# A hybrid encoder layer on eight cores: stores issued by another engine, and a new order of the products in the second phase

## The diff under test

GpSimd issues the sixteen stores of `ub` in place of SyncE; each spatial product goes between the `u` and the `b` of its pair, with the PSUM ring taken in that order; and in block 0 the conv groups are spread as 0, 2, 2, 2, 2, 2, 3, 3 over the pairs, not 2 for each. ScalarE copies the first windows after the first gate.

```diff
@@ conv_slots @@
         if i == 0:
-            return [0] * 4, [2] * 8
+            return [0] * 4, [0] + [2] * 5 + [3] * 2
@@ the PSUM ring @@
         for c in range(8):
+            P.take(("u", i, c))
             if c:
                 P.take(("sp", i, c - 1))
-            P.take(("u", i, c))
             P.take(("b", i, c))
@@ sync_prog @@
-            def store_yb(i, h):
-                sp.wait_ge(s_sp, 8 * i + 4 * (h + 1))
-                sp.dma_start(out=yb_ap[i, h], in_=ub[:, 4 * h:4 * h + 4, :]).then_inc(st_yb[h], 16)
...
             for i in range(NB):
                 if i >= 1:
-                    store_yb(i - 1, 1)
                     load_hT(i + 1)
...
                 for c in range(8):
                     conv_dmas(("u", i, c))
-                    if c == 4:
-                        store_yb(i, 0)
-            store_yb(NB - 1, 1)
@@ pool_prog @@
+            def store_yb(i, h):
+                po.wait_ge(s_sp, 8 * i + 4 * (h + 1))
+                po.dma_start(out=yb_ap[i, h], in_=ub[:, 4 * h:4 * h + 4, :]).then_inc(st_yb[h], 16)
...
-            for t in range(4 * NB):
-                if 22 <= t < 30 and t % 2 == 0:
-                    cast(wg, 2, ld_wg, t - 22, t - 20)
-                v_rstd(t)
+            for i in range(NB):
+                for t in range(4 * i, 4 * i + 4):
+                    if 22 <= t < 30 and t % 2 == 0:
+                        cast(wg, 2, ld_wg, t - 22, t - 20)
+                    v_rstd(t)
+                store_yb(i, 0)
+                if i < NB - 1:
+                    store_yb(i, 1)
             for t in range(4):
                 c_rstd(t)
+            store_yb(NB - 1, 1)
@@ pe_prog @@
                 for c in range(8):
+                    fm(("u", i, c), wb[:, 0, :, :], i, c)
                     if c:
                         spatial(i, c - 1)
-                    fm(("u", i, c), wb[:, 0, :, :], i, c)
                     fm(("b", i, c), wb[:, 2, :, :], i, c)
@@ act_prog @@
-                if i == 0:
-                    windows(conv_order[0])
                 for c in range(8):
                     n = 8 * i + c
+                    if n == 1:
+                        windows(conv_order[0])
                     windows(slot_after.get(("u", i, c)))
```

## The program it belongs to

```python
h = rms_norm(x, norm_g) * (1.0 + scale) + shift
z = h @ w_in                                  # 1024 -> 6144
a, a_glu, a_gate, u, v, b_gate = split(z)     # six parts of 1024
# group A
a = a * sigmoid(a_glu)
a = depthwise_conv(a, conv_w) + conv_b        # 31 taps
y_a = silu(layer_norm(a)) * silu(a_gate)
# group B, by chunks of 128 positions and 8 heads of 128 channels
v = layer_norm(v)
v = einsum("hpq,bnqhd->bnphd", w_s, v) + b_s  # the spatial product
y_b = u * v * silu(b_gate)
x = rms_norm(x + gate * (concat(y_a, y_b) @ w_out), final_g)
```

## Where the time went without the edit

| | |
|---|---|
| time, median of 3 runs | 1022.55 us (1022.44 to 1023.29) |
| profiled execution: span of the slowest core | 1021.4 us |
| spans of the eight cores | 1014.2 to 1021.4 us |
| PE busy | 975.8 us (96%) |
| DVE / ACT / POOL busy | 547.8 / 417.6 / 110.7 us |
| share of the chain that ended last | PE 90%, DMA 5% |
| mean DMA rate | 200 GB/s |

### One profiled run, no edit

One profiled execution on the slowest core, in us unless ns is written; L12 is line 12 of the kernel. 1 busy time (PEld: TensorE's weight loads), 2 busy tenths in 40 slices (PEclk: granted clock), 3 DMA queues, 4 the chain that ended last, 5 costly groups with the idle time before them and its releaser, 6 DMA issues.

```text
span 1021.4 us, 18049 instructions; the slowest of 8 cores (1014.2 to 1021.4 us)
## 1 busy us (share of the span) xinstructions
PE 975.8 (96%) x5928; PEld 480.4 (47%) x5928; DVE 547.8 (54%) x1050; ACT 417.6 (41%) x719; POOL 110.7 (11%) x188
## 2 busy tenths in 40 slices
PE   0699999999999999999999999999999999999997
PEld 0444444444445555445555554454444444444443
DVE  4644345444336766656676756655453735537243
ACT  2452443443335636444535442145244242442511
POOL 2000101111100000000001000011211202112011
PEclk9889999999999999999999999999999999999998
DMA  8995598788778798988879784445546444564342
GB/s 270 334 315 169 190 252 189 217 240 204 177 208 230 211 249 214 259 265 194 252 181 261 222 214 80 161 140 196 185 143 222 148 165 166 177 202 151 110 145 102
DMA packets 128466, 204.52 MB, mean 200 GB/s; under 512 B 82246, under 2 KB 90438, under 8 KB 121208
## 3 DMA queue, kind: packets, MB, share of 16 engines
q1 hardware_dynamic: 121608, 178.72, 59.0%
q0 software_dynamic: 6768, 24.64, 9.4%
HBM read 160.99 MB, written 50.74 MB: 207 GB/s over the span
## 4 chain that ended last, share of the span: by engine, by line
PE 90%; DMA 5%; DVE 1%; issue 1%; SPq 1%; ACT 1%; POOL 0%; DVEq 0%; POOLq 0%; ACTq 0%
PE ps L778 31%; PE ps L825 22%; PE ps L743 20%; PE ps L875 9%; DMA sb_T<-taps_scratch 3%; PE ps L770 2%; PE ps L724 2%; DMA sb_ada<-w_mod 2%; PE ps L787 1%; PE ps L805 1%; PE ps L711 1%; PE ps L758 1%; DVE sb_accq L1102 0%; SPq L467 0%; ACT sb_hT L925 0%
## 5 line engine op out<-in xcount | busy, mean ns | idle before, releaser
L778 PE MATMUL ps<-sb_hT,sb_wb 128*128 128x512 bf16 x1024 | 233.0, 381 | 0.0
L743 PE MATMUL ps<-sb_wa,sb_hT 128*128 128x512 bf16 x960 | 210.0, 379 | 0.9 <-ACT sb_hT L925 0.9
L778 PEld LDWEIGHTS ps<-sb_hT,sb_wb 128*128 128x128 bf16 x1024 | 97.7, 98 | 107.5 <-issue 2.1
L743 PEld LDWEIGHTS ps<-sb_wa,sb_hT 128*128 128x128 bf16 x960 | 93.3, 98 | 112.2 <-issue 3.0
L825 PE MATMUL ps<-sb_wout,sb_sga 128*128 128x512 bf16 x512 | 120.9, 379 | 0.0
L825 PE MATMUL ps<-sb_wout,sb_ybt 128*128 128x512 bf16 x512 | 120.9, 379 | 0.0
L875 PE MATMUL ps<-sb_wb,sb_hT 128*128 128x512 bf16 x512 | 114.7, 379 | 0.0
L778 PE MATMUL ps<-sb_hT,sb_wg 128*128 128x512 bf16 x512 | 111.8, 379 | 0.0
L1177 DVE SCALAR_TENSOR_TENSOR sb_Gt<-sb_th,ps 128x512 bf16<-128x512 bf16 x64 | 43.7, 686 | 111.4 <-PE ps L743 110.3
L1061 ACT ACTIVATE sb_sgb<-ps 128x512 bf16<-128x512 f32 x64 | 38.2, 597 | 140.4 <-PE ps L778 140.4
L963 ACT ACTIVATE sb_Gp<-sb_Gw 128x336 bf16<-128x336 bf16 x128 | 94.1, 774 | 1.5 <-DMA sb_Gw<-glu_scratch 1.5
(11 more groups left out here) (83 smaller groups left out, 899.9 us busy)
## 6 DMA issues: line engine op xcount, KB each, us to landing
sb_T<-taps_scratch SPq DMA_DIRECT2D x32, 1024.0 KB, 10.2
sb_xt<-x SPq DMA_DIRECT2D x32, 512.0 KB, 9.4
sb_hT<-hT_scratch SPq DMA_DIRECT2D x16, 1024.0 KB, 10.1
sb_xres<-x SPq DMA_DIRECT2D x32, 512.0 KB, 3.7
out<-sb_xres POOLq DMA_DIRECT2D x31, 512.0 KB, 3.2
sb_Gw<-glu_scratch SPq DMA_DIRECT2D x8, 1344.0 KB, 13.5
conv_scratch<-sb_Gw SPq DMA_DIRECT2D x8, 1029.0 KB
sb_ada<-w_first SPq DMA_DIRECT2D x16, 512.0 KB, 18.4
```

What stands on the lines that cost most here:

```text
L743: mm = pe.matmul(ps[:, b, :], lhsT=hT[:, (t // 4) % 2, j, (t % 4) * 128:(t % 4) * 128 + 128], rhs=wa[:, s, j, 512 * u:512 * u + 512], star ...
L778: mm = pe.matmul(ps[:, b, :], lhsT=w[:, j, c * 128:(c + 1) * 128], rhs=hT[:, n % 2, j, :], start=(j == 0), stop=(j == KD - 1))
```

## Timing with the edit

New time over old: 0.9956, so close to no change.

The changed kernel takes 1017.17 us, median of 4 (1016.55 to 1020.80), against 1022.5 us. The ratio is 0.9956, interval 0.9942 to 0.9969: 4.5 us faster by the ratio (3.2 to 5.9) and 5.3 us by the medians.

The account below looks back on a forecast made before the run. The second phase was taken as bound by TensorE, with only its gaps to win: 2.4 us from the product order plus 2.3 us from table waits, 4.7 us off 1022.55, gives 1017.8 us, range 1014.5 to 1022.0.

Parts of the forecast that it names:

- 2.4 us of waits in the product order: Second phase, slowest core: TensorE's waits for the conv's first windows (1.5 us) and normalised v (0.9 us) go.
- 2.3 us of waits for the tap tables: Second phase: with stores on GpSimd, half of 4.5 us of waits for T and a slow pair goes.
- The price after a wait: Pair after the longer T wait: 5.04 us in place of 3.45 us at a lower clock, counted as 1.6 us.
- 1.5 for the first windows: Block 0: without a conv group behind the first pair, windows have about 4 us more, so the 1.5 us wait goes.
- 0.9 for vhat: Spatial product behind u starts about 1.7 us later, against waits of at most 0.6 us; 0.9 us in two waits goes.
- nothing added on the path: Product order and conv groups: the 2.4 us of waits go and the path gets no new cost.
- the term put at nothing: GpSimd has only one small power to compute per v slot, so the stores should not delay it.
- The strongest rival: Stores beside T loads delay two or three tables by 3.4 us each; about 1027 us; slower by over 0.2%: 0.10.

## Afterwards

### Why the prediction was right, and where two of its terms were not

The forecast was 1017.8 us, 4.7 us faster, from 2.4 us of waits in the product order and 2.3 us of waits for the tap tables. The kernel took 1017.17 us. The total was right, but in part by luck: both gains came out at or above their terms, and two costs that it put at nothing, a new wait of 0.8 us and 1.3 us at the end of the kernel, took the difference back.

**The main cause.** The gain has two parts, and they add up. The new order of the products gave 3.1 us, with the stores on SyncE (1022.5 to 1019.4 us) as well as with the stores on GpSimd (1020.3 to 1017.2 us). Moving the stores gave 2.2 us in either order, which is some 3.5 us of table waits and slow pairs less 1.3 us at the kernel's end. These figures are differences of medians and uncertain by 1 us or more: the ratios put the order alone at 2.0 to 4.6 us and the stores alone at 0.2 to 2.6 us.

The table waits came about because the 512 KB stores of `ub` stood ahead of the 1 MB loads of the tap tables T in SyncE's queue, where a load can go only once TensorE has freed its buffer and then takes about 10 us to land. In the kernel before, such waits sum to 23.6 us over the eight cores, and in the changed kernel to 4.5 us. Three different edits removed them: the stores on GpSimd with the old order (3.9 us left), the new order with the stores still on SyncE but behind the next table loads (5.2 us left), and the new order with stores of a quarter of the bytes at the old place (0.5 us left). The new order alone left 15.0 us, on seven cores of eight.

**The table waits: mechanism right, size somewhat small.** The prediction counted on half of 4.5 us (2.9 us of waits for T and 1.6 us of a slow pair), because the stores' bytes would now run beside the loads. They do, and the loads landed as fast (median 9.6 us after, 10.2 before, on the slowest cores). Most of the waits went. With the new order in place, what their going was worth can be read three ways: 2.2 us from the stores on GpSimd, to which the 1.3 us of the kernel's end is added, 3.5 us; 2.5 us from the stores later on SyncE (1019.4 to 1016.9 us); 3.4 us from the quarter stores (1016.0 us). By the ratios the same three give 2.4 to 2.6 us. So it was 2.4 to 3.5 us, against the 2.3 us of the sum. The time is that of the slowest core of eight, so it counts the worst core's wait and not the mean one: over the whole change the upper quartile of the core spans fell from 1019.1 to 1014.2 us, the lower one from 1014.3 to 1012.7 us.

**The price after a wait.** The prediction added 1.6 us for a pair that ran at a lower clock after the wait. This can be more: in the changed kernel's profile one core still waited 3.7 us for a table, and the first pair took 6.18 us in place of 3.45 us. TensorE had been busy before the wait, at a granted clock of 1.00. After it the clock was 0.50, which is the lower level of 1.2 GHz, from 446 to 450 us, 0.54 to 452 us, and 1.00 again from there on. One of these stretches (the clock is the third figure from the end):

```profile
448.00:450.00 2.00, 2.00 (x6) 0.69 (x5) 0.00 (x0) 0.00 (x0) 0.00 (x0) 0.50 0.79 305
```

That core took 1019.2 us where five others took 1012.1 to 1013.3 us. But not every wait is followed by it: on one core of the kernel with the stores alone on GpSimd, a wait of 1.7 us was followed by a pair of the usual length. The Trainium skill, "TensorE: Matmul & The Clock Gate", Part 1, has the array at 1.2 GHz after idling and at 2.4 GHz when busy. The trace agrees, with 0.50 behind the wait of 3.7 us and 1.00 ahead of it.

**The waits in the product order: near in size, wrong in a step.** The prediction let 2.4 us go (1.5 for the first windows, 0.9 for vhat, the normalised v) with nothing added on the path. That step failed: moving the products and the conv groups also moves who takes which PSUM bank. A new wait of 0.8 us came at the start of block 1. With three conv groups behind the last pair of block 0, the next v slot takes the bank of the last `u`, which is free only when ScalarE has made the gate (0.61 us) and VectorE has multiplied (0.70 us). No run isolates the three groups; the chain and the ring show it. And of the 0.9 us for vhat, 0.2 us stayed in block 1, now as a wait of a `u` product for the bank of the last v slot. Against that, the pause behind the first pair became 0.1 us shorter in each of six middle blocks, which the prediction did not count. On cores without table waits the stretch from the first v matmul to the last matmuls took 718.14 us with the new order and 720.62 us with the old: 2.5 us, the predicted size by another sum. At the slowest core it was 3.1 us.

**GpSimd: the term put at nothing.** The prediction said that the stores should not delay GpSimd, and the trace of the changed kernel shows no wait of TensorE for GpSimd's powers of the v slots. But the kernel's end grew. From the last group of matmuls to the end of the span it took 9.2 to 9.3 us with all stores on SyncE, 9.9 us with eight of them on GpSimd and 10.5 to 10.6 us with sixteen, on every core: about 0.08 us for each. The chain up to the last output store is equally long in all of them, 6.0 us; the rest lies behind it. So 1.3 us of the gain were given back where nobody looked.

**The strongest rival did not come.** It had the stores, now beside the table loads, hold back several tables by 3.4 us each. What speaks against it is the 4.5 us of table waits left with the whole change, and 5.2 us with the stores kept in the same queue but later. On the core that still waited 3.7 us, GpSimd did issue a store, at 429.70 us, while SyncE's queue was held ahead of the late table; no run tells whether that store had a part in it. The Trainium skill, "DMA: Bandwidth & Descriptors", section "Issuing engines are not separate DMA queues", says that DMAs of any issuing engine end up on the same 16 DMA engines and interleave. The runs show that another engine was not needed: SyncE with the stores behind the table loads took 1016.9 us. They also show that what matters is which bytes stand in front of which within one queue: an issue held for 9.31 us harmed nobody once the table was ahead of it.

What stays open: what the chip does in the extra 0.08 us for each store behind the last instruction, and why the pause behind a block's first pair is 0.1 us shorter with the new order.

### What to carry to other kernels

When a load that the bottleneck engine waits for follows a store in one queue, move the store behind the load first; here that gave all that moving it to another engine gave, and the end of the kernel did not grow by 1.3 us. On eight cores look at the spread of the core spans and not only at the slowest core's sum: a rare wait with the clock dip behind it, 4.0 to 6.5 us together on one core here, is what the time pays for. When work is moved between slots and banks are handed out in program order, look up who held the bank that each slot takes next, and how long the chain is that empties it, before calling the move free.

### What the hardware showed that was not expected

- Each store issued by GpSimd lengthened the end of the kernel by about 0.08 us (9.3, 9.9 and 10.6 us from the last matmuls to the end with 0, 8 and 16 of them), though all had landed more than 300 us earlier.
- A DMA issue of SyncE was held for 9.31 us without cost, since what stood behind it was not due yet.
- Cutting only the stores' bytes, 512 to 128 KB each, took the waits for tables from 15.0 to 0.5 us over eight cores, though the stores make up only 1 MB of the 11 MB or so that a block moves (an estimate: 236 and 238 GB/s in two stretches of 48 us on core 2 of the changed kernel).
